# Down products of an FFN's first two groups by seven block products too: tile pairs interleaved, one copy from bank to bank a step, shared column sums

## The chip, the cores and the metric

The kernel runs on the 8 cores of one Trainium2 chip. Each core works on one prompt of 2048 positions and 16 sample tokens, with all weights. The cores exchange nothing. The time is the device time in microseconds of the slowest core.

## The reference

Two layers, and in each: half a SwiGLU FFN, a mixer (a Conformer convolution in layer 0, a short gated convolution in layer 1), and half a SwiGLU FFN again. So there are four FFNs (f = 0 to 3), each with a model width of 1024 and a hidden width of 2816:

```python
def swiglu(x, w_gate, w_up, w_down):
    return (jax.nn.silu(x @ w_gate) * (x @ w_up)) @ w_down

x = x + FFN_RES_WEIGHT * swiglu(rms_norm(x, ffn1_norm[i]), ...)   # FFN_RES_WEIGHT = 0.5
x = x + m                                                          # the mixer
x = x + FFN_RES_WEIGHT * swiglu(rms_norm(x, ffn2_norm[i]), ...)
```

## The kernel before

**Layout.** Features lie on the 128 partitions, tokens on the free axis. `X` is the residual in float32 (8 blocks of 128 features, 2064 tokens), `XN` the normed input in bfloat16, `HB` the hidden activations of one group of blocks. The tokens fall into five tiles: four of 412 columns and a last one of 416 (with the samples). The four equal ones form two pairs, p = 0 (tiles 0, 1) and p = 1 (tiles 2, 3).

**An FFN.** The 22 hidden blocks are worked in three groups of 6, 8 and 8 (`FFN_GROUPS`). In a group, gate and up products fill `HB` two blocks (j, j+1) at a time; then the down stage adds the group's part to X for all 8 output blocks m and 5 tiles. A down product (`"down"`) is n matmuls (n = 6 or 8) into one PSUM bank, and VectorE's update at L1419 computes X = 0.5 * bank + X. The third group's down stage (`tiled_final_stage`) also feeds the next norm.

**Block products.** Gate and up of most pairs of blocks are already computed by seven products of half depth instead of eight (`seven_products`, Strassen's scheme in Winograd's form): the 2x2 blocks of a weight (two depth halves, two output blocks) meet the 2x2 blocks of the input (two depth halves, two tiles of a pair). It needs sums of weight blocks, which POOL makes (`weight_sums`, L1646 to L1651, four for each weight, two sets of room) and sums over columns, which VectorE makes once an FFN (`column_sum`, L1369 to L1380). Sum 1 is made in place, over half of tile n1 in XN. Results are put together in PSUM by ScalarE's copies (L1225) and VectorE's adds (L1395), and gates (L1405). The last tile is always plain (`products`, silu L1215, gate L1356).

**The order of work.** The class `Order` yields one list of steps, and each engine walks the same list and picks its own; what an engine does is in that order, and semaphores name what it waits for. All matmuls of these stages are issued at L922, in the helper `group`. A weight unit (two blocks wide, 6 or 8 deep) lies in one of six slots of a ring; POOL loads the next unit into a slot (`refill`, L1571) when the last product of the old one is done. Banks are taken from a queue of six; `freed` holds the mark behind which a bank is free.

Of the kernel before, what the change touches and what calls it, by code (L numbers as in the profile page):

```python
# [22 lines left out]
KC = 8  # L23
# [68 lines left out]
O_WSUM = O_TSUM + NPAIR * 3 * 4 * TW * 2  # L92
O_ACCB = max(O_SB + 4096, O_QS + 512, O_WSUM + 12 * 1024)
# [94 lines left out]
class Order:  # L188
# [3 lines left out]
    def __init__(self):  # L192
        self.use_banks(6)
        self.next_stat = 0
        self.next_set = 0
        self.sum_set = {}
        self.next_st = 0
        self.later = collections.deque()
        self.sum_bank = {}
# [86 lines left out]
    def first_group(self):  # L286
# [14 lines left out]
        for i, (j, ti) in enumerate(order):  # L301
# [13 lines left out]
            if (j, ti) in ((1, 4), (3, 4), (5, 4)):  # L315
                yield from self.pair_done(0, j, ("products", 0, j, ti))

# [17 lines left out]
    def weight_sums(self, f, j):  # L335
        self.sum_set[f, j] = self.next_set
        self.next_set ^= 1
        yield "weight_sums", f, j, self.sum_set[f, j]

    def seven_products(self, f, j, p):  # L340
        ga, gb, ua, ub, gc, uc = [self.banks.popleft() for _ in range(6)]
        self.banks.extend((gb, ub, ga, gc, ua, uc))
        g = "gate", (ga, gb, gc)
        u = "up", (ua, ub, uc)
        key = f, j, p, self.sum_set[f, j]
        yield ("seven", 1) + g + key
        yield ("first_copy",) + g + key
        yield ("seven", 2) + g + key
        yield ("sum11",) + g + key
        yield ("seven", 1) + u + key  # L350
        yield ("first_copy",) + u + key
        yield ("seven", 2) + u + key
        yield ("sum11",) + u + key
        yield ("quarter", 0, 0, gb, ub, 0) + key
        yield ("seven", 6) + g + key
        yield ("second_copy",) + g + key
        yield ("seven", 5) + g + key
        yield ("seven", 6) + u + key
        yield ("second_copy",) + u + key
        yield ("seven", 7) + g + key  # L360
        yield ("third_copy",) + g + key
        yield ("sum22",) + g + key
        yield ("seven", 5) + u + key
        yield ("seven", 7) + u + key
        yield ("third_copy",) + u + key
        yield ("sum22",) + u + key
        yield ("quarter", 1, 1, gb, ub, 1) + key
        yield ("seven", 4) + g + key
        yield ("quarter_silu", 1, 0, ga, ua, 0) + key
        yield ("seven", 3) + g + key  # L370
        yield ("sum12",) + g + key
        yield ("quarter_silu", 0, 1, gc, uc, 1) + key
        yield ("seven", 4) + u + key
        yield ("quarter_gate", 1, 0, ga, ua, 0) + key
        yield ("seven", 3) + u + key
        yield ("sum12",) + u + key
        yield ("quarter_gate", 0, 1, gc, uc, 1) + key

    def ffn(self, f, hold=3):
        rate = 4 if f == 1 else 2  # L380
        for gi, (j0, n) in enumerate(FFN_GROUPS):
            if f == 0 and gi == 0:
                yield from self.first_group()
            for j in range(j0, j0 + n, 2):
                if f == 0 and gi == 0:
                    continue
                if j + 2 < j0 + n:
                    yield from self.weight_sums(f, j + 2)
                if j == 0:
                    for it, (jj, ti) in enumerate(FIRST_ORDER):  # L390
# [3 lines left out]
                        if 4 <= it < 8:  # L394
                            yield "column_sum", f, 0, it - 4
                    yield from self.pair_done(f, j + 1, ("products", f, j + 1, NT - 1))
                    continue
                yield from self.seven_products(f, j, 0)
                if j > 2:
                    yield from self.seven_products(f, j, 1)  # L400
                for jj in range(2):
                    item = yield from self.products(f, j + jj, NT - 1)
                    yield from self.gate(item)
                    if j == 2:
                        yield "column_sum", f, 1, 2 * jj
                        yield "column_sum", f, 1, 2 * jj + 1
                if j == 2:
                    yield from self.seven_products(f, j, 1)
                    yield from self.pair_done(f, j, ("seven", f, j, 1, "up", 3))
                else:  # L410
                    yield from self.pair_done(f, j, ("products", f, j + 1, NT - 1))
            if gi < len(FFN_GROUPS) - 1:
                for m in range(KC):
# [1430 lines left out]
```

## Time and profile before

| | us |
|---|---|
| median of 3 runs | 2256.21 |
| lowest and highest of them | 2254.77, 2651.85 |
| the profiled execution | 2252.91 |
| its span, slowest core (of 2248.2 to 2251.4) | 2251.4 |

The profile is one execution; its span runs from the first to the last instruction of the slowest core, and 1.5 us of the execution's time lie around it. Times in it are microseconds from the span's start. PE is TensorE's matmul, PEld its weight load, DVE VectorE, ACT ScalarE, POOL GpSimd. "Idle before" an instruction is the time its engine stood still just ahead of it, with what ended that.

### The profile page before, as it was taken

What the parts mean: (1) busy time and instruction counts of PE and PEld (TensorE: products, weight loads), DVE (VectorE), ACT (ScalarE), POOL (GpSimd) and SP (SyncE); (2) the same over time, 40 slices, a digit from 0 to 9 for tenths busy, and PEclk for the clock granted to TensorE, in tenths of its full rate; (3) what the DMA queues carried; (4) which work ended last, traced back from release to release, by engine and by line L of the source; (5) the groups of instructions that cost most, each with busy time, mean ns of one, the idle gap of its engine ahead of it and who ended that gap; (6) DMA issues with size and microseconds to landing.
All of it is one profiled execution on the core that took longest, in us unless ns stands there. A gap on an engine that the chain in (4) does not pass through costs nothing.

```text
span 2251.4 us, 34117 instructions; the slowest of 8 cores (2248.2 to 2251.4 us)
## 1 busy us (share of the span) xinstructions
PE 2225.0 (99%) x13578; PEld 1231.8 (55%) x13578; DVE 1226.9 (54%) x2099; ACT 790.3 (35%) x1492; POOL 805.0 (36%) x756
## 2 busy tenths in 40 slices
PE   8999999999999999999999999999999999999998
PEld 3555555555445555555555555555555555555554
DVE  3365444563578654444565544456655665544446
ACT  4414224442476314214443141344322441330444
POOL 2343043430576343034361332325100552422425
PEclk9999999999999999999999999999999999999999
DMA  9243424257402243323333243331423244333224
GB/s 210 29 57 38 48 29 48 47 71 173 85 2 31 36 57 38 47 29 38 38 46 40 38 49 46 38 38 19 59 38 31 29 52 52 38 38 47 35 32 151
DMA packets 189263, 116.47 MB, mean 52 GB/s; under 512 B 12336, under 2 KB 186576, under 8 KB 189104
## 3 DMA queue, kind: packets, MB, share of 16 engines
q0 software_dynamic: 170048, 90.66, 32.0%
q1 hardware_dynamic: 18512, 22.78, 3.5%
q8 instruction: 107, 1.75, 0.3%
q10 hardware_dynamic: 544, 0.85, 0.1%
q14 instruction: 52, 0.43, 0.1%
HBM read 183.29 MB, written 14.88 MB: 88 GB/s over the span
## 4 chain that ended last, share of the span: by engine, by line
PE 95%; DMA 2%; DVE 1%; POOL 1%; ACT 1%; issue 0%; SPq 0%; DVEq 0%; POOLq 0%; ACTq 0%
PE ps L922 92%; PE ps L1058 2%; DMA arena<-xT 1%; DVE arena L1349 1%; DMA arena<-vb 0%; PE ps L1077 0%; DMA vb<-arena 0%; POOL arena L1607 0%; ACT L1186 0%; POOL arena L1580 0%; DVE arena L1419 0%; DVE arena L1344 0%; ACT arena L1186 0%; SPq L1706 0%; POOL arena L858 0%
## 5 line engine op out<-in xcount | busy, mean ns | idle before, releaser
L922 PE MATMUL ps<-arena 128*128 128x412 bf16 (+1 forms) x12239 | 2141.4, 337 | 3.0 <-DVE arena L1349 2.7
L922 PEld LDWEIGHTS ps<-arena 128*128 128x128 bf16 x12239 | 1192.1, 98 | 952.3 <-DVE arena L1349 7.5
L1225 ACT ACTIVATE arena<-ps 128x412 f32<-128x412 f32 x456 | 234.4, 514 | 669.4 <-PE ps L922 669.4
L1395 DVE TENSOR_TENSOR ps<-arena,ps 128x412 f32<-128x412 f32 x456 | 269.2, 591 | 291.1 <-ACT arena L1225 215.2
L1419 DVE SCALAR_TENSOR_TENSOR arena<-ps,arena 128x412 f32<-128x412 f32 (+1 forms) x479 | 280.5, 587 | 241.0 <-PE ps L922 240.3
L1607 POOL TENSOR_TENSOR arena<-arena 128x412 f32<-128x412 f32 (+3 forms) x222 | 236.3, 1064 | 178.5 <-ACT arena L1161 164.4
L1349 DVE SCALAR_TENSOR_TENSOR arena<-arena,ps 128x412 bf16<-128x412 f32 (+2 forms) x270 | 164.8, 639 | 70.4 <-ACT ps L1190 70.3
L1356 DVE TENSOR_TENSOR arena<-arena,ps 128x416 bf16<-128x416 f32 (+1 forms) x136 | 79.1, 585 | 224.6 <-ACT arena L1215 224.5
L1161 ACT ACTIVATE arena<-arena 128x412 f32<-128x412 f32 (+1 forms) x254 | 135.8, 545 | 177.0 <-DVE arena L1419 115.9
L1571 POOL DMA_DIRECT2D arena<-ffn_w_gate x43 | 38.7, 900 | 444.0 <-PE ps L922 442.4
L1405 DVE TENSOR_TENSOR arena<-arena,ps 128x412 bf16<-128x412 f32 x304 | 176.8, 582 | 24.0 <-ACT arena L1234 0.5
L1234 ACT ACTIVATE arena<-ps 128x412 f32<-128x412 f32 x304 | 147.2, 513 | 82.4 <-DVE ps L1395 82.4
L1215 ACT ACTIVATE arena<-ps 128x416 f32<-128x416 f32 (+1 forms) x136 | 69.9, 516 | 277.3 <-PE ps L922 272.6
L1571 POOL DMA_DIRECT2D arena<-ffn_w_down x48 | 42.2, 881 | 301.7 <-PE ps L922 301.7
L1571 POOL DMA_DIRECT2D arena<-ffn_w_up x43 | 38.1, 886 | 186.4 <-PE ps L922 186.4
L1646 POOL TENSOR_TENSOR arena<-arena 128x512 bf16<-128x512 bf16 x76 | 88.2, 1160 | 26.0 <-DMA arena<-ffn_w_gate 17.4
L1651 POOL TENSOR_TENSOR arena<-arena 128x512 bf16<-128x512 bf16 x76 | 92.3, 1214 | 6.0
L1647 POOL TENSOR_TENSOR arena<-arena 128x512 bf16<-128x512 bf16 x76 | 89.9, 1183 | 0.0
L1649 POOL TENSOR_TENSOR arena<-arena 128x512 bf16<-128x512 bf16 x76 | 89.6, 1179 | 0.0
L1058 PE MATMUL ps<-arena 128*32 128x512 bf16 x1088 | 64.7, 380 | 1.7 <-issue 1.2
L1447 DVE SCALAR_TENSOR_TENSOR arena<-ps,arena 128x412 bf16<-128x412 f32 (+1 forms) x40 | 25.6, 643 | 50.6 <-ACT arena L1242 50.6
L1571 POOL DMA_DIRECT2D arena<-b_w_in x12 | 10.5, 885 | 110.6 <-PE ps L922 110.6
(95 smaller groups left out, 676.6 us busy)
## 6 DMA issues: line engine op xcount, KB each, us to landing
arena<-ffn_w_gate POOLq DMA_DIRECT2D x43, 512.0 KB, 8.2
arena<-ffn_w_up POOLq DMA_DIRECT2D x43, 512.0 KB, 10.0
arena<-ffn_w_down POOLq DMA_DIRECT2D x32, 512.0 KB, 9.5
yT<-arena SPq DMA_DIRECT2D x16, 412.0 KB, 3.3
arena<-ffn_w_down POOLq DMA_DIRECT2D x16, 384.0 KB, 7.6
arena<-a_w_pw POOLq DMA_DIRECT2D x12, 512.0 KB, 14.1
arena<-b_w_in POOLq DMA_DIRECT2D x12, 512.0 KB, 9.2
vb<-arena SPq DMA_DIRECT2D x8, 512.0 KB, 5.7
```

Source lines behind the costliest of these rows:

```text
L922: mm = e.matmul(psum[:, b, 0:w], lhs, rhs, start=(k == 0 and not onto), stop=(k == len(terms) - 1), skip_group_check=onto)
L1058: mm = e.matmul(psum[32 * g:32 * g + 32, b, :], DGW[:, sl * 4 + g, j, :], V4[:, c * 4 + g, VPAD - j:VPAD - j + PW], start=(j == 0), stop=( ...
L1161: e.activation(out=ring[:, 1 + i % nr, 0:w], in_=X[:, m, t0:t0 + w], func=AF.Square)._wait_ge(*must(x_of_norm(n, ti, m))).then_inc(*square ...
L1225: e.activation(out=SQF[:, row, 0:TW], in_=psum[:, ba, 0:TW], func=AF.Copy)._wait_ge(*must(sevened.at(*q, i))).then_inc(*copied.up(*q, n))
L1234: e.activation(out=ST[:, s, 0:TW], in_=psum[:, bg, 0:TW], func=AF.Silu)._wait_ge(*must(ready)).then_inc(*silued.up(f, j + m, ti))
L1349: e.scalar_tensor_tensor(out=dst[:, c, t0:t0 + w], in0=X[:, c, t0:t0 + w], scalar=ccol(NORM_GAIN[n] + c), in1=root_of(n, ti, bank), op0=AL ...
L1395: e.tensor_tensor(out=psum[:, out, 0:TW], in0=SQF[:, row, 0:TW], in1=psum[:, other, 0:TW], op=ALU.add)._wait_ge(*must(ready)).then_inc(*qu ...
L1405: e.tensor_tensor(out=HB[:, jj, t0:t0 + TW], in0=ST[:, s, 0:TW], in1=psum[:, bu, 0:TW], op=ALU.mult)._wait_ge(*must(silued.at(f, j + m, ti ...
L1419: e.scalar_tensor_tensor(out=X[:, m, t0:t0 + w], in0=psum[:, b, 0:w], scalar=0.5, in1=X[:, m, t0:t0 + w], op0=ALU.mult, op1=ALU.add)._wait_ge(
L1571: e.dma_start(out=slot_view(u), in_=unit_source(u)).then_inc(*unit_in[SLOT[u]].up(u))
L1607: e.tensor_tensor(out=out[:, 0:w], in0=other[:, 0:w], in1=mine[:, 0:w], op=ALU.add).then_inc(*added.up(n, ti, m))
L1651: e.tensor_tensor(out=s3, in0=a12, in1=s1, op=ALU.subtract)._wait_ge(*must(weight_summed.at(f, j, kind, 1))).then_inc(*weight_summed.up(f, ...
```

## The change

The down stages of the first two groups of each FFN use the seven products too. The unit is (f, "down", group, mp): output blocks 2 mp and 2 mp + 1, all n hidden blocks. `seven_downs` replaces eight plain products (two blocks, four tiles) by 14 of n/2 matmuls; the last tile stays plain, two products behind them. The two pairs of tiles are interleaved. The first product's bank is copied once by ScalarE into a second bank (`down_clone`); products 2 and 6 are accumulated onto the copy and onto the original. There are no adds between banks: VectorE adds parts of banks to X, six updates a pair (`down_add`), and later products into the same bank wait until the update has read it. In the names of the updates, 11 and 12 are the first output block in tiles n0 and n1, 21 and 22 the second.

```diff
+    def seven_downs(self, f, gi, mp):
+        a0, b0, a1, b1, c0, c1 = [self.banks.popleft() for _ in range(6)]
+        self.banks.extend((b0, b1, c0, a0, c1, a1))
...
+        for i, p, after in ((1, 0, "clone"), (1, 1, "clone"), (5, 0, "22c"), (2, 0, "11"), (6, 0, "12a"), (5, 1, "22c"), (2, 1, "11"),
+                            (6, 1, "12a"), (7, 0, "22a"), (3, 0, "12c"), (7, 1, "22a"), (4, 0, "21"), (3, 1, "12c"), (4, 1, "21")):
+            yield from self.seven(i, unit, banks[p], gi, p)
+            yield "down_clone" if after == "clone" else "down_add", unit, gi, mp, p, banks[p], after
+            if mp == 3:
+                if i == 6:
+                    self.x_sums(f, gi + 1, p, (2,))
+                if i == 4:
+                    self.x_sums(f, gi + 1, p, (4,))
+            if (i, p) in ((6, 1), (3, 0), (4, 0), (4, 1)):
+                yield from self.spare(1)
```

What a product waits for beside its operands and a free bank, and the update:

```diff
+                    ready = {2: [cloned.at(unit, p)], 6: [cloned.at(unit, p)], 7: [part_added.at(unit, p, "12a")],
+                             4: [updated.at(FFN_FIRST_UPDATE[f] + gi, 2 * unit[-1] + 1, 2 * p + 1)], 3: [part_added.at(unit, p, "22c")]}.get(i, [])
...
+                b = {"11": bb, "22c": bc, "12c": bc}.get(part, ba)
+                ready = sevened.at(unit, p, {"11": 2, "22c": 5, "12c": 3, "12a": 6, "22a": 7, "21": 4}[part])
+                before = {"12c": part_added.at(unit, p, "12a"), "22a": part_added.at(unit, p, "22c")}.get(part, x_before(upd, m, ti))
...
+                e.scalar_tensor_tensor(out=X[:, m, t0:t0 + TW], in0=psum[:, b, 0:TW], scalar=0.5, in1=X[:, m, t0:t0 + TW],
+                                       op0=ALU.mult, op1=ALU.add)._wait_ge(*must(ready)).then_inc(*done[0])
...
+                e.activation(out=psum[:, bb, 0:TW], in_=psum[:, ba, 0:TW], func=AF.Copy)._wait_ge(
+                    *must(sevened.at(unit, p, 1))).then_inc(*cloned.up(unit, p))
```

**Sums over columns.** The down products need four sums over H for each pair and group (`h_sum`, n/2 blocks of 412 columns, sum 1 in place in `HB`). They share room with sums 2 and 4 of the normed input (`x_sum`), which therefore are made again for the next group in the fourth step of the down stage; sums 1 and 3 of XN stay. The sums go through a queue, `aside`, and are put between other steps of VectorE one or a few at a time:

```diff
+    def spare(self, n):
+        for _ in range(n):
+            if self.aside:
+                self.made.add(self.aside[0])
+                yield self.aside.popleft()
...
                 yield from self.seven_products(f, j, 0)
                 if j > 2:
-                    yield from self.seven_products(f, j, 1)
+                    if not last and j + 2 == j0 + n:
+                        self.h_sums(f, gi, 0)
+                    yield from self.seven_products(f, j, 1, release=True)
+                    if not last and j + 2 == j0 + n:
+                        self.h_sums(f, gi, 1)
                 for jj in range(2):
                     item = yield from self.products(f, j + jj, NT - 1)
                     yield from self.gate(item)
...
+                    yield from self.spare(3)
...
+            if not last:
+                yield from self.spare(8)
+                for mp in range(4):
+                    yield from self.seven_downs(f, gi, mp)
+                    for m in (2 * mp, 2 * mp + 1):
+                        yield "down", f, gi, m, NT - 1, self.bank()
+                        yield from self.spare(1)
+                        if f == 0 and gi == 0 and m < 4:
+                            self.x_sums(0, 0, m // 2, ((3, 1)[m % 2],))
+                    yield from self.next_sums()
+                    yield "refill", (f, "down", j0, mp), ("down", f, gi, 2 * mp + 1, NT - 1)
+                yield from self.spare(8)
```

**Sums of weights.** They are now made unit by unit, three units ahead, in three places (one of them in the root's buffer `RS`); a place is free when product 3 of the second pair of the unit in it is done (`place_read`). Down units have such sums too. `seven_products` has room for three sums of VectorE (`spare(1)` behind its first gate, behind the second and at its end), and with `release=True` for the weight sums of two further units, at the end of gate's and of up's products.

Where VectorE's instructions stand at the end of the second group of FFN 0, before. L1405 are gates of block products, L1356 of the last tile, L1419 the updates of X:

```order
L1395 TENSOR_TENSOR ps<-arena,ps 128x412
L1405 TENSOR_TENSOR arena<-arena,ps 128x412
L1356 TENSOR_TENSOR arena<-arena,ps 128x416 x2
L1419 SCALAR_TENSOR_TENSOR arena<-ps,arena 128x412 x4
L1419 SCALAR_TENSOR_TENSOR arena<-ps,arena 128x416
```

The same place in the changed kernel. L1554 and L1471 are the gates, L1514 the sums over H, L1528 the updates behind block products, L1568 those behind plain ones:

```order
L1554 TENSOR_TENSOR arena<-arena,ps 128x412
L1514 TENSOR_TENSOR arena<-arena 128x1648
L1471 TENSOR_TENSOR arena<-arena,ps 128x416
L1514 TENSOR_TENSOR arena<-arena 128x1648 x2
L1514 TENSOR_TENSOR arena<-arena 128x4x412
L1471 TENSOR_TENSOR arena<-arena,ps 128x416
L1514 TENSOR_TENSOR arena<-arena 128x1648 x2
L1528 SCALAR_TENSOR_TENSOR arena<-ps,arena 128x412 x12
L1568 SCALAR_TENSOR_TENSOR arena<-ps,arena 128x416 x2
```

Six sums over H (the last two of the first pair and all four of the second) have come between the last block product's gate and the first update: one ahead of the last tile's two gates, three between them, two behind. A step now has twelve updates in a row.

The fourth step of that down stage in the changed kernel (before, it is updates alone; L1493 are sums of the normed input):

```order
L1528 SCALAR_TENSOR_TENSOR arena<-ps,arena 128x412 x6
L1493 TENSOR_TENSOR arena<-arena 128x1648
L1528 SCALAR_TENSOR_TENSOR arena<-ps,arena 128x412 x2
L1493 TENSOR_TENSOR arena<-arena 128x1648
L1528 SCALAR_TENSOR_TENSOR arena<-ps,arena 128x412 x2
L1493 TENSOR_TENSOR arena<-arena 128x1648
L1528 SCALAR_TENSOR_TENSOR arena<-ps,arena 128x412 x2
L1493 TENSOR_TENSOR arena<-arena 128x1648
L1568 SCALAR_TENSOR_TENSOR arena<-ps,arena 128x416 x2
```

The first two of these sums stand ahead of the updates that the fourth products wait for.

FFN 0's first group has plain pairs only. There VectorE has, between the last gates and the first twelve updates, all eight sums over H:

```order
L1471 TENSOR_TENSOR arena<-arena,ps 128x416 x2
L1514 TENSOR_TENSOR arena<-arena 128x1236
L1514 TENSOR_TENSOR arena<-arena 128x3x412
L1514 TENSOR_TENSOR arena<-arena 128x1236 x3
L1514 TENSOR_TENSOR arena<-arena 128x3x412
L1514 TENSOR_TENSOR arena<-arena 128x1236 x2
L1528 SCALAR_TENSOR_TENSOR arena<-ps,arena 128x412 x12
```

## Rows read from the trace of the kernel before

**Rows 1.** The page: busy time of each engine; the granted clock in 40 slices.
```profile
PE 2225.0 (99%) x13578; PEld 1231.8 (55%) x13578; DVE 1226.9 (54%) x2099; ACT 790.3 (35%) x1492; POOL 805.0 (36%) x756
...
PEclk9999999999999999999999999999999999999999
```

**Rows 2.** TensorE's waits (matmul and weight load): total us, times, longest us.
```profile
PEld ps L922 <- DVE arena L1349: 7.5, 15, 1.3
...
PE ps L953 <- ACT arena L1140: 8.5, 5, 5.8
PE ps L922 <- DVE arena L1349: 2.7, 10, 0.9
```

**Rows 3.** Timeline, DVE, FFN 0's first down stage: start, us, line, count, idle before.
```profile
112.08 0.59 DVE L1356 TENSOR_TENSOR arena<-arena,ps 128x416 bf16<-128x416 f32 x1 [2.23 <-ACT arena L1215]
...
114.67 0.59 DVE L1419 SCALAR_TENSOR_TENSOR arena<-ps,arena 128x412 f32<-128x412 f32 x1 [0.46 <-PE ps L922]
115.71 0.59 DVE L1419 SCALAR_TENSOR_TENSOR arena<-ps,arena 128x412 f32<-128x412 f32 x1 [0.46 <-PE ps L922]
```

**Rows 4.** Timeline of a down stage with eight matmuls a product, all engines.
```profile
290.04 2.60 PE L922 MATMUL ps<-arena 128*128 128x412 bf16 x14
290.21 2.19 PEld L922 LDWEIGHTS ps<-arena 128*128 128x128 bf16 x13
...
290.41 0.59 DVE L1419 SCALAR_TENSOR_TENSOR arena<-ps,arena 128x412 f32<-128x412 f32 x1 [0.80 <-PE ps L922]
...
291.80 0.59 DVE L1419 SCALAR_TENSOR_TENSOR arena<-ps,arena 128x412 f32<-128x412 f32 x1 [0.81 <-PE ps L922]
```

**Rows 5.** Timeline of weight loads that wait for VectorE, at 83 us.
```profile
82.71 1.76 DVE L1349 SCALAR_TENSOR_TENSOR arena<-arena,ps 128x416 bf16<-128x416 f32 x3
...
84.52 0.64 PEld L922 LDWEIGHTS ps<-arena 128*128 128x128 bf16 x5 [0.46 <-DVE arena L1349]
```

**Rows 6.** Groups by form: an update of X; a copy out of PSUM.
```profile
L1419 DVE SCALAR_TENSOR_TENSOR arena<-ps,arena 128x412 f32<-128x412 f32 x384 | 224.5, 586 | 195.3 <-PE ps L922 194.9
...
L1225 ACT ACTIVATE arena<-ps 128x412 f32<-128x412 f32 x456 | 234.4, 514 | 669.4 <-PE ps L922 669.4
```

**Rows 7.** Two of the column sums' four lines: ns min/median/max, first to last start.
```profile
L1369 DVE TENSOR_TENSOR arena<-arena x8: 1008/1077/2408, 117.3 to 1847.1; 128x1648 bf16<-128x1648 bf16 x8
L1380 DVE TENSOR_TENSOR arena<-arena x8: 1005/1017/1471, 133.0 to 1850.9; 128x1648 bf16<-128x1648 bf16 x8
```

**Rows 8.** Timeline of POOL, its sums of weights alone and beside VectorE's.
```profile
134.15 1.17 POOL L1646 TENSOR_TENSOR arena<-arena 128x512 bf16<-128x512 bf16 x1
135.27 1.15 POOL L1647 TENSOR_TENSOR arena<-arena 128x512 bf16<-128x512 bf16 x1
...
733.71 1.15 POOL L1649 TENSOR_TENSOR arena<-arena 128x512 bf16<-128x512 bf16 x1
734.93 1.81 POOL L1651 TENSOR_TENSOR arena<-arena 128x512 bf16<-128x512 bf16 x1
```

**Rows 9.** Timeline of DVE: a column sum beside POOL's; four updates queued.
```profile
734.26 1.47 DVE L1374 TENSOR_TENSOR arena<-arena 128x1648 bf16<-128x1648 bf16 x1
...
140.55 2.06 DVE L1419 SCALAR_TENSOR_TENSOR arena<-ps,arena 128x412 f32<-128x412 f32 x4
```

**Rows 10.** Timeline of DVE, end of block products and the last tile's gates.
```profile
329.51 0.59 DVE L1395 TENSOR_TENSOR ps<-arena,ps 128x412 f32<-128x412 f32 x1
330.20 0.58 DVE L1405 TENSOR_TENSOR arena<-arena,ps 128x412 bf16<-128x412 f32 x1
332.87 0.59 DVE L1356 TENSOR_TENSOR arena<-arena,ps 128x416 bf16<-128x416 f32 x1 [2.08 <-ACT arena L1215]
335.68 0.59 DVE L1356 TENSOR_TENSOR arena<-arena,ps 128x416 bf16<-128x416 f32 x1 [2.23 <-ACT arena L1215]
```

**Rows 11.** TensorE at the start: timeline; window of 10 to 20 us, PEclk behind POOL.
```profile
16.56 3.63 PE L922 MATMUL ps<-arena 128*128 128x412 bf16 x10 [0.20 <-DVE arena L1349]
...
10.00:20.00 10.00, 7.36 (x27) 2.67 (x26) 4.53 (x8) 3.12 (x4) 7.40 (x9) 0.83 1.24 234
```

More of the change, by code:

```diff
@@ L333, in tiled_final_stage, with plain_pair, start_sums @@
         self.queue_norm(nxt, NT - 1)
[L335 to L340, printed above, removed]
+    def plain_pair(self, f, j):
+        return j < (6 if f == 0 else 2)
+    def start_sums(self, f):
+        assert not self.sums_ahead
+        self.nsum = 0
+        for gi, (j0, n) in enumerate(FFN_GROUPS):
+            for j in range(j0, j0 + n, 2):
+                if not self.plain_pair(f, j):
+                    self.sums_ahead.extend([(f, "gate", j), (f, "up", j)])
+            if gi < len(FFN_GROUPS) - 1:
+                self.sums_ahead.extend((f, "down", j0, mp) for mp in range(4))
@@ new lines, in seven, with seven_products @@
+    def seven(self, i, unit, banks, gi, p):
+        f = unit[0]
+        if i in (1, 5, 6, 7, 4):
+            kind = "h_sum" if unit[1] == "down" else "x_sum"
+            for need in {5: [1], 6: [2], 7: [3], 4: [4]}.get(i, []):
+                assert (kind, f, 0 if kind == "x_sum" and need in (1, 3) else gi, p, need) in self.made
+        yield "seven", i, unit, banks, gi, p, self.sum_place[unit]
+    def seven_products(self, f, j, p, release=False):
+        gi = sum(j >= j0 for j0, _ in FFN_GROUPS) - 1
@@ new lines, in tensor @@
+                    marks = [weight_summed.at(unit, 1), summed_at[2]]
+                else:
+                    b, left, right = ba, weight_sum(place, 2, r), columns[3]
+                    marks = [weight_summed.at(unit, 2), summed_at[3]]
+                group(b, TW, [(left[:, k, :], right[:, k, :], marks + ready if k == 0 else []) for k in range(r)],
+                      sevened.up(unit, p, i), onto=i in (3, 4, 6, 7) or kind == "down" and i == 2)
+                if kind == "down" and i == 4:
+                    upd = FFN_FIRST_UPDATE[f] + gi
+                    m = 2 * unit[3]
+                    freed[ba] = updated.at(upd, m + 1, 2 * p)
+                    freed[bb] = updated.at(upd, m, 2 * p)
+                    freed[bc] = updated.at(upd, m, 2 * p + 1)
+                elif kind != "down" and i == 3:
+                    by = silued if kind == "gate" else gated
+                    freed[ba] = by.at(f, j + 1, 2 * p)
+                    freed[bb] = by.at(f, j + 1, 2 * p + 1)
+                    freed[bc] = by.at(f, j, 2 * p + 1)
@@ L1653, in gpsimd @@
-                set_read[s] = sevened.at(f, j, 1, "up", 3)
+                r = dict(FFN_GROUPS)[j] // 2 if kind == "down" else 4
+                wv = slot_view(unit)
+                s0, s1, s2, s3 = (weight_sum(place, i, r) for i in range(4))
+                a11, a21 = wv[:, 0:r, 0:128], wv[:, 0:r, 128:256]
+                a12, a22 = wv[:, r:2 * r, 0:128], wv[:, r:2 * r, 128:256]
+                e.tensor_tensor(out=s0, in0=a21, in1=a22, op=ALU.add).then_inc(*weight_summed.up(unit, 0))
+                e.tensor_tensor(out=s2, in0=a11, in1=a21, op=ALU.subtract).then_inc(*weight_summed.up(unit, 2))
```

341 lines of the change are left out of this document (198 added, 143 removed).

## The prediction

> **What bounds the kernel now.** I read the page first, then TensorE's waits, then the timeline of the stages that the change rewrites. The page shows a busy matmul engine for 99% of a span of 2251.4 us, the granted clock at nine tenths or more in every slice (its upper level, 2.4 GHz), and VectorE (DVE) at 54%, POOL at 36% [rows 1]. A busy matmul engine is not yet one without stalls, so the list of waits matters: TensorE's largest waits are for the first input squares and the first norm (8.5, 7.5 and 2.7 us), at the start of the program. None is for L1419, the update of X after a down product, nor for the sums of the block products [rows 2]. So in the stages in question the time is the number of matmuls times their spacing. The spacing follows from the updates after six matmuls each: they start 1.04 us apart (114.67, 115.71), that is 0.174 us a matmul; with eight it is 1.39 us, again 0.174 [rows 3, 4]. Every matmul removed is worth that, until something else comes late. The work behind it has slack today: between two updates VectorE waits 0.46 us for TensorE with six matmuls, 0.81 us with eight [rows 3, 4].
>
> **What is removed.** A step of two output blocks and two pairs of tiles took 8n matmuls (n is 6 or 8) and takes 14 products of n/2, so 7n. Four steps a group save 24 or 32, the two groups 56, four FFNs 224 matmuls: 224 x 0.174 = 39.0 us. That is the ceiling, 1.7%; a measurement of this kernel tells about 2% from no change, so even the ceiling stays inside it.
>
> **What is added, and where it lies.** ScalarE gets a copy from bank to bank for each pair and step (64 a whole FFN). A copy of that size out of PSUM takes 0.514 us [rows 6]; none goes into PSUM, and I take 0.52; ScalarE has nothing else in a down stage of these groups. POOL gets 128 more sums of weights (four for each of 32 blocks) at 1.15 us with a spacing of 1.12 [rows 8], so up to 4.5 us in a step of 9.4 us or more, plus 0.87 us for a transfer's issue: covered. Their result is wanted two blocks later. VectorE gets 64 sums over columns of H and 32 more over columns of the normed input. The nearest rows are today's column sums, 1.01 us at the least, which I take for one alone, and up to 2.41 [rows 7]; for three rows instead of four I take three quarters, 0.78 with the fixed part. These sums are where the price is, since VectorE's queue is in order and each update now holds up a product.
>
> **One step without sums.** Times are from the step's start. A product of three matmuls takes 0.523 us. An update starts 0.20 us after its group could be followed by the next: groups of 0.174 us spacing from 290.04 end at 290.21 and 291.60, and the updates start at 290.41 and 291.80 [rows 4]. It takes 0.587 us [rows 6], and TensorE starts 0.05 us after the VectorE work that it waits for (82.71 + 1.76 = 84.47, weights load at 84.52) [rows 5]. So a product that waits for an update needs 0.84 us, and each of the three critical ones (the second pair's seventh product and both fourth ones) has two products in between, 1.05 us: slack 0.20 us. Queued updates follow each other at 0.495 us (four in 2.06 us) [rows 9], under 0.523. The copy needs 0.20 + 0.52 + 0.05 = 0.77 of 1.05 us. So three steps of four cost nothing, with little to spare; in groups of eight (0.70 us a product) there is more.
>
> **The fourth step.** Sums of the normed input stand behind the sixth, eighth and later updates of it, since the down stage overwrote them. In a group of six the sum starts at 4.83, so the update 22a of the first pair starts at 5.75 and ends at 6.34: its fourth product, due at 5.76, starts at 6.39 (0.63 late). The next sum brings the second pair's 22a to end at 8.25 where its fourth product is due at 7.43: 0.87 more. Together 1.5 us, in groups of eight 0.1 + 0.5 = 0.6. Four each: 8.4 us. In FFN 0 a sum also stands at that place in the second and third step of the first group, 0.65 us each: 1.3 us.
>
> **The start of a down stage.** Here the sums over H of the second pair must follow its last gate, among the two gates of the last tile, and the stage's first updates queue behind them. From the end of the block products (T) today's gates start at T+3.56 and T+6.37 (332.87 and 335.68; the sum at 329.51 starts 0.20 behind T) [rows 10]; the down stage starts at T+5.6. The third update (12a), which frees the bank for the ninth product, must be done at T+9.8 in groups of six, T+11.2 in groups of eight. POOL at that time makes eight sums of weights. Where both engines sum, today's rows show them taking turns: VectorE's sum from 734.26 to 735.73 starts to move when POOL's ends at 734.86, POOL's next, begun at 734.93, takes 1.81 instead of 1.15, and a round of one sum of each lasts 0.87 + 1.01 = 1.88 us [rows 8, 9].
> The Trainium skill (SBUF — State Buffer, Terms) says of the port pair that VectorE and GpSimd share: "Lock-allocated, exclusive, held for the full instruction". The rows agree with this; with sharing of any lesser kind the sum would be that of the second case below.
> With turns, in groups of eight, the sums end between T+11.8 and T+12.9 and 12a at T+13.3 to T+14.4: late by 2.2 to 3.2 us with the small waits before it, I take 2.7. In groups of six (0.65 + 0.75 a round) 12a ends at T+11.7, 1.9 us late, and the same once more at the second pair, 0.4: 2.35 us. In FFN 0's first group, whose pairs are plain, all eight sums stand in one row behind the last gate [rows 3]. The third product waits 1.9 us for the first in-place sum, the fifth 0.4, the second pair's fifth 3.6, and 12a's reader 2.1: 8.0 us. In all 8.0 + 3 x 2.35 + 4 x 2.7 = 25.9 us.
>
> **The sum.** -39.0 + 8.4 + 1.3 + 25.9 = -3.4 us. Against the profiled execution (2252.9 us, of which the span is 2251.4) this gives 2249.5; the median of the runs lies 3.3 us above that execution, so 2252.8 us. Bounds: if no sum met another (VectorE's at 1.01 us each), the starts would cost 5.9 + 3 x 0.9 + 4 x 0.1 = 9.0 us instead of 25.9, so 2236. If each of some 30 sums that meet POOL's took the 2.41 us of the worst row [rows 7] and not 1.88 or 1.4, some 20 us would come on top, 2273; the median of that line is 1.08, so this end is far.
>
> **Rivals.**
> 1. *The saving mostly arrives.* The sums miss POOL's, or POOL's start later than I place them. For: the medians of two of today's lines of column sums are 1.08 and 1.02 us [rows 7], so many meet nothing. Against: POOL's two sets are released by the last block products, just ahead. Time 2236, or 2228 if the fourth steps are free too.
> 2. *Slower than before: the updates don't keep TensorE's pace.* Place: the twelve updates in a row of each step of a group of six. Two queued VectorE operations of which the second waits for the first stand 0.69 us apart (329.51, 330.20) [rows 10]; an update of the same X block waits for an earlier one. At a spacing of 0.69 the ninth update ends at 1.77 + 8 x 0.69 + 0.64 = 7.93 us and the fourteenth product, due at 6.80, is 1.2 us late, in 16 steps 18.5 us: 2271. It decides from 0.55 us a piece. Against: the two updates of a block are two or more places apart in the queue, and updates in a row go at 0.495.
> 3. *The clock falls.* In FFN 0 TensorE stands still for up to 3.6 us. At the program's start, where it worked 7.4 of 10 us, ten matmuls took 3.63 us, 0.36 apiece, and the granted clock was 0.83 for the stretch [rows 11]. A few us at the lower level (1.2 GHz) cost as many again: 2256, inside my own range.
> 4. *The weight sums come late.* With turns POOL's sums for the third block end near T+12, their use starts near T+26; I see no room for it.
>
> **Chances.** My case 0.55, the first rival 0.28, the second 0.10, the clock or POOL 0.07. The range 2233 to 2268 holds my case, the lower bound of the first and most of the way to the second. More than 2% faster lies under 2211, beyond the ceiling: 0.01. Over 2% slower lies above 2301, only if several of these came together: 0.03.
>
> **What would show it.** Matmuls of the main line fall from 12239 by 224. If I am right, TensorE has waits for VectorE of some 35 us that were not there: for the updates (mostly at the first and the last step of a down stage) and for the sums over H; the steps between run at 9.4 and 12.6 us; sums of VectorE during POOL's take 1.4 us and more. I am wrong if the starts show under 1 us of waits, if each step loses time in its second half, or if TensorE waits for POOL.

## The result and the profile after

| | before | changed |
|---|---|---|
| time, us | 2256.21 | 2268.2 and 2269.5 |
| ratio to before, with its interval | | 1.0056 (1.0032 to 1.0081), that is 2268.8 |
| span of the profiled execution, slowest core | 2251.4 | 2266.6 |

The change makes the kernel slower by 0.56%, 12.6 us, where I had forecast 3.4 us less; 2268.8 lies 0.8 us above my range and well within 2% of no change. In three of the changed kernel's five runs one or both dies ran at a lower clock for long stretches, so its time, like all times from here on, is taken from the undisturbed runs.

The cores, which ran within 3.2 us of each other before, now differ by 8.3 us, and the granted clock differs with them (span and mean granted TensorE clock of the fastest and the slowest core):

```profile
core 2: 2258.3 us, clock 0.995
...
core 5: 2266.6 us, clock 0.993
```

The page of the changed kernel, the engines and two groups that the change touches (us busy and mean ns of one, then idle time before them and what ended it):

```profile
PE 2204.8 (97%) x13354; PEld 1209.9 (53%) x13354; DVE 1393.3 (61%) x2319; ACT 822.1 (36%) x1556; POOL 968.8 (43%) x884
...
L1014 PE MATMUL ps<-arena 128*128 128x412 bf16 (+1 forms) x12015 | 2118.2, 338 | 38.7 <-DVE arena L1528 24.8
...
L1341 ACT ACTIVATE ps<-ps 128x412 f32<-128x412 f32 x64 | 31.9, 499 | 285.0 <-PE ps L1014 284.6
```

TensorE works 20.2 us less than in [rows 1] (2204.8 against 2225.0, where busy time also counts the slower matmuls below), yet the span is 15.2 us longer: 97% busy instead of 99%. The 224 matmuls are gone (12015 of the main line). Its waits now name what was on no list in [rows 2]: L1528, the updates, L1514, the sums over H, and L1471, the last tile's gates (TensorE's waits for VectorE: total us, times, longest us):

```profile
PEld ps L1014 <- DVE arena L1528: 39.9, 43, 2.9
...
PE ps L1014 <- DVE arena L1528: 24.8, 26, 2.5
...
PEld ps L1014 <- DVE arena L1471: 8.2, 8, 1.4
...
PE ps L1014 <- DVE arena L1514: 5.8, 2, 4.9
```

A wait may be listed for the weight load and again for the matmul behind it, so these lines aren't added up. For the size I take the starts of TensorE's matmuls: what two neighbours stand further apart than 0.175 us, counted where they are over 0.22 us apart. (A record lasts some 0.34 us, and the next matmul may start 0.175 behind it, so an idle time in a row is 0.16 less than this excess.) Summed over the slowest core that is 20.5 us before and 74.7 after; -39.0 + 54.2 = +15.2, the difference of the spans. What this leaves out, the smaller spacings and the time before the first matmul and behind the last, moves by 1 us or less each and nearly cancels. So to within about 1 us the loss is all in stalls and slow matmuls of TensorE.

**The start of FFN 0's first down stage** (timeline, PE: start, us, line, count, idle before):

```profile
117.08 3.01 PE L1014 MATMUL ps<-arena 128*128 128x412 bf16 x9 [4.92 <-DVE arena L1514]
120.95 1.74 PE L1014 MATMUL ps<-arena 128*128 128x412 bf16 x9 [0.85 <-DVE arena L1514]
124.25 1.22 PE L1014 MATMUL ps<-arena 128*128 128x412 bf16 x6 [1.55 <-DVE arena L1528]
125.73 2.45 PE L1014 MATMUL ps<-arena 128*128 128x412 bf16 x13 [0.26 <-DVE arena L1528]
```

The four waits come to 5.1 + 1.0 + 1.7 + 0.4 = 8.2 us. And the nine matmuls behind the first take 3.01 us, 0.33 apiece, the nine behind the second 1.74, 0.175 apiece: the clock fell. On VectorE and on POOL at that time (timelines; the eight sums over H stand in one row, L1795 to L1799 are POOL's sums of weights):

```profile
112.21 10.50 DVE L1514 TENSOR_TENSOR arena<-arena 128x1236 bf16<-128x1236 bf16 x8
```

```profile
112.72 0.89 POOL L1720 DMA_DIRECT2D arena<-ffn_w_up  x1
113.61 0.94 POOL L1795 TENSOR_TENSOR arena<-arena 128x384 bf16<-128x384 bf16 x1
114.48 0.93 POOL L1796 TENSOR_TENSOR arena<-arena 128x384 bf16<-128x384 bf16 x1
115.35 0.92 POOL L1797 TENSOR_TENSOR arena<-arena 128x384 bf16<-128x384 bf16 x1
116.35 1.36 POOL L1799 TENSOR_TENSOR arena<-arena 128x384 bf16<-128x384 bf16 x1
```

and the eight and their like by line (ns, minimum, median, maximum):

```profile
L1514 DVE TENSOR_TENSOR arena<-arena x64: 796/1324/3830, 112.2 to 2047.6; 128x1236 bf16<-128x1236 bf16 x32, 128x1648 bf16<-128x1648 bf16 x32
```

The longest of the 64, 3.83 us, is the second of these eight: from 113.1 to 116.9 it stands through a transfer's issue and three sums of POOL, and moves in the gap before L1799. It takes 3.82 to 3.83 on all eight cores. It isn't the only one that lost more than one turn. Of the sums of the normed input, 1.01 us alone, three took 2.50, 2.51 and 2.84 us (ns, minimum, median, maximum):

```profile
L1493 DVE TENSOR_TENSOR arena<-arena x60: 997/1006/2840, 130.7 to 2097.4; 128x1648 bf16<-128x1648 bf16 x60
```

Each of the three stands through the rest of one sum of POOL's and a whole further one, and all four moved only in the gap before L1799, the one of POOL's four sums that waits for the sum just ahead of it.

**The start of a second group's down stage**, where all four cost alike; FFN 0's (PE, then DVE, then POOL):

```profile
266.88 2.27 PE L1014 MATMUL ps<-arena 128*128 128x412 bf16 x12 [1.03 <-DVE arena L1471]
271.64 13.55 PE L1014 MATMUL ps<-arena 128*128 128x412 bf16 x76 [2.49 <-DVE arena L1528]
```

```profile
255.72 1.85 DVE L1514 TENSOR_TENSOR arena<-arena 128x1648 bf16<-128x1648 bf16 x1
...
259.16 0.58 DVE L1554 TENSOR_TENSOR arena<-arena,ps 128x412 bf16<-128x412 f32 x1
259.66 1.01 DVE L1514 TENSOR_TENSOR arena<-arena 128x1648 bf16<-128x1648 bf16 x1
260.59 0.58 DVE L1471 TENSOR_TENSOR arena<-arena,ps 128x416 bf16<-128x416 f32 x1
261.09 5.24 DVE L1514 TENSOR_TENSOR arena<-arena 128x1648 bf16<-128x1648 bf16 x3
266.25 0.57 DVE L1471 TENSOR_TENSOR arena<-arena,ps 128x416 bf16<-128x416 f32 x1
266.75 3.35 DVE L1514 TENSOR_TENSOR arena<-arena 128x1648 bf16<-128x1648 bf16 x2
270.02 6.70 DVE L1528 SCALAR_TENSOR_TENSOR arena<-ps,arena 128x412 f32<-128x412 f32 x12
```

```profile
261.65 1.92 POOL L1795 TENSOR_TENSOR arena<-arena 128x512 bf16<-128x512 bf16 x1
```

Both engines pay at each turn: three sums of VectorE take 5.24 us instead of 3 x 1.01, POOL's 1.92 instead of 1.15. TensorE waits 1.2 us for the last gate, L1471, and 2.65 us for the third update: 3.85 us in all. The 76 matmuls behind them run 13.55 us with no more than 0.07 us of stall, so steps without sums cost nothing.

**The clock** (windows of core 5: us, PE, PEld, DVE, ACT and POOL busy, granted clock, DMA):

```profile
113.00:123.00 10.00, 4.75 (x18) 1.98 (x18) 9.37 (x9) 0.00 (x0) 4.63 (x5) 0.83 0.99 103
...
604.00:611.00 7.00, 4.58 (x60) 1.84 (x56) 4.24 (x6) 3.34 (x5) 3.61 (x3) 0.77 0.02 4
...
953.00:960.00 7.00, 4.89 (x19) 2.34 (x20) 5.41 (x11) 0.00 (x0) 1.44 (x2) 0.76 0.77 94
```

Core 5 falls to the lower level (1.2 GHz) seven times between its start and its end: in the first or second group's down stage of every FFN, and once in the mixer (604 us); core 0 falls twice. Before, no core fell there at all. All cores have the same stalls, but not all fall behind each. Nor need a stall be long for it. In the first group's down stage of FFN 1 TensorE's waits are 0.42, 1.74 and 0.43 us, and behind the last of them core 5 falls (PE):

```profile
809.20 4.11 PE L1014 MATMUL ps<-arena 128*128 128x412 bf16 x13 [0.26 <-DVE arena L1528]
```

Five more such falls stand behind the same three waits in FFN 1 to 3, on cores 1, 4, 5, 6 and 7.

### The profile page after: what moved, and what is told of

It is laid out like the page before. It is cut to its first block, busy times and chain, and to the rows that moved or that the text cites. A ratio compares the mean times of both kernels' runs of the same rounds, so it can differ in the third digit from the quotient of the medians.

```text
span 2266.6 us, 34455 instructions; the slowest of 8 cores (2258.3 to 2266.6 us)
## 1 busy us (share of the span) xinstructions
PE 2204.8 (97%) x13354; PEld 1209.9 (53%) x13354; DVE 1393.3 (61%) x2319; ACT 822.1 (36%) x1556; POOL 968.8 (43%) x884
## 3 DMA queue, kind: packets, MB, share of 16 engines
q8 instruction: 106, 1.74, 0.3%
## 4 chain that ended last, share of the span: by engine, by line
PE 87%; DVE 7%; DMA 2%; issue 2%; ACT 1%; POOL 1%; SPq 0%; DVEq 0%; POOLq 0%; ACTq 0%
PE ps L1014 85%; DVE arena L1514 3%; PE ps L1169 2%; DVE arena L1528 2%; DMA arena<-xT 1%; DVE arena L1464 1%; DVE ps L1544 1%; DVE arena L1554 1%; DMA arena<-vb 0%; PE ps L1188 0%; DMA vb<-arena 0%; DVE arena L1493 0%; ACT L1297 0%; POOL arena L1729 0%; ACT arena L1336 0%
## 5 line engine op out<-in xcount | busy, mean ns | idle before, releaser
L1014 PE MATMUL ps<-arena 128*128 128x412 bf16 (+1 forms) x12015 | 2118.2, 338 | 38.7 <-DVE arena L1528 24.8
L1014 PEld LDWEIGHTS ps<-arena 128*128 128x128 bf16 x12015 | 1169.0, 98 | 988.0 <-DVE arena L1528 39.9
L1795 POOL TENSOR_TENSOR arena<-arena 128x512 bf16<-128x512 bf16 (+1 forms) x108 | 125.8, 1165 | 696.3 <-PE ps L1014 675.5
L1528 DVE SCALAR_TENSOR_TENSOR arena<-ps,arena 128x412 f32<-128x412 f32 x384 | 209.6, 582 | 48.2 <-PE ps L1014 35.1
L1471 DVE TENSOR_TENSOR arena<-arena,ps 128x416 bf16<-128x416 f32 (+1 forms) x136 | 78.8, 583 | 193.7 <-ACT arena L1326 193.7
L1554 DVE TENSOR_TENSOR arena<-arena,ps 128x412 bf16<-128x412 f32 x304 | 176.7, 581 | 24.8 <-DVE ps L1544 1.4
L1568 DVE SCALAR_TENSOR_TENSOR arena<-ps,arena 128x412 f32<-128x412 f32 (+1 forms) x223 | 129.3, 584 | 80.3 <-PE ps L1014 80.0
L1796 POOL TENSOR_TENSOR arena<-arena 128x512 bf16<-128x512 bf16 (+1 forms) x108 | 136.7, 1266 | 0.0
L1799 POOL TENSOR_TENSOR arena<-arena 128x512 bf16<-128x512 bf16 (+1 forms) x108 | 132.1, 1223 | 8.5
L1341 ACT ACTIVATE ps<-ps 128x412 f32<-128x412 f32 x64 | 31.9, 499 | 285.0 <-PE ps L1014 284.6
L1797 POOL TENSOR_TENSOR arena<-arena 128x512 bf16<-128x512 bf16 (+1 forms) x108 | 133.1, 1233 | 0.0
L1514 DVE TENSOR_TENSOR arena<-arena 128x1236 bf16<-128x1236 bf16 (+1 forms) x64 | 85.4, 1344 | 2.1
L1493 DVE TENSOR_TENSOR arena<-arena 128x1648 bf16<-128x1648 bf16 x60 | 72.5, 1209 | 0.0
## 6 DMA issues: line engine op xcount, KB each, us to landing
arena<-a_w_pw POOLq DMA_DIRECT2D x12, 512.0 KB, 13.9
```

The lines of the kernel that those rows point to most:

```text
L1014: mm = e.matmul(psum[:, b, 0:w], lhs, rhs, start=(k == 0 and not onto), stop=(k == len(terms) - 1), skip_group_check=onto)
L1514: e.tensor_tensor(out=h_sum(p, i, r), in0=one, in1=two, op=ALU.subtract).then_inc(*h_summed.up(f, gi, p, i))
L1528: e.scalar_tensor_tensor(out=X[:, m, t0:t0 + TW], in0=psum[:, b, 0:TW], scalar=0.5, in1=X[:, m, t0:t0 + TW], op0=ALU.mult, op1=ALU.add)._w ...
L1554: e.tensor_tensor(out=HB[:, jj, t0:t0 + TW], in0=ST[:, s, 0:TW], in1=psum[:, bu, 0:TW], op=ALU.mult)._wait_ge(*must(silued.at(f, j + m, ti ...
L1796: e.tensor_tensor(out=s2, in0=a11, in1=a21, op=ALU.subtract).then_inc(*weight_summed.up(unit, 2))
L1797: e.tensor_tensor(out=s1, in0=s0, in1=a11, op=ALU.subtract)._wait_ge(*must(weight_summed.at(unit, 0))).then_inc(*weight_summed.up(unit, 1))
```

## The experiments

In one batch four kernels were built on the changed one. The kernel before had a median of 2253.5 us on that chip; 1.0056 times this, 2266.1, is what the changed kernel is set at there (it did not run beside them, and the interval of the ratio is 5.5 us to either side).

**e1_pool_behind.** POOL's sums of weights for a group's second down unit, and with them the third's behind it, wait until the H sums are done (in FFN 0's first group the third's alone), and stand later in POOL's order; nothing else changes.

```diff
+                if kind == "down" and unit[3] == (2 if (f, j) == (0, 0) else 1):
+                    for x in new(h_summed.at(f, [j0 for j0, _ in FFN_GROUPS].index(j), 1, 4)):
+                        e.wait_ge(*x)
...
-                    yield from self.seven_products(f, j, 1, release=True)
+                    yield from self.seven_products(f, j, 1, release=last or j + 2 < j0 + n)
...
+                    if not last and j + 2 == j0 + n:
+                        yield from self.next_sums()
+                        yield from self.next_sums()
```

> POOL makes the weight sums of a group's second and third down unit (in FFN 0's first group: of the third) only when VectorE has made its last sum over H; nothing else moves. Theory A (the starts of the down stages are dear because the two engines take turns at the port): the sums over H fall to 1.01 us (eight blocks) and 0.80 us (six), TensorE's stall at the start of a second group from 3.85 us to under 0.5, of a first group of FFN 1 to 3 from 2.6 to about 1.0, in FFN 0 from 8.2 to about 6, and the clock stays up outside FFN 0: 4 x 3.5 + 3 x 1.6 + 2 = 21 us of stalls and 2 to 8 us of clock less than the changed kernel's 2269, so 2240 to 2246. Rival (VectorE's queue alone is too long, POOL does not matter): the stalls fall by under 0.5 us each, 2262 or more.

Measured: 2234.7 us, 0.9915 (0.9896 to 0.9935) of before, 31 us under the changed kernel. The same place as above, on TensorE, VectorE and POOL:

```profile
249.79 35.43 PE L1017 MATMUL ps<-arena 128*128 128x412 bf16 x201
```

```profile
259.10 3.06 DVE L1517 TENSOR_TENSOR arena<-arena 128x1648 bf16<-128x1648 bf16 x3
262.07 0.58 DVE L1474 TENSOR_TENSOR arena<-arena,ps 128x416 bf16<-128x416 f32 x1
262.57 2.13 DVE L1517 TENSOR_TENSOR arena<-arena 128x1648 bf16<-128x1648 bf16 x2
```

```profile
264.91 1.15 POOL L1801 TENSOR_TENSOR arena<-arena 128x512 bf16<-128x512 bf16 x1 [1.44 <-DVE arena L1517]
```

The three sums take 3.06 us instead of 5.24, with the same code on the same data, and 201 matmuls run through the place of both stalls. So it was the meeting of the two engines, and nothing in the sums themselves. The stalls: second groups 0.07 us each instead of 3.85, first groups of FFN 1 to 3 0.75 instead of 2.58, FFN 0 6.0 instead of 8.2 (my bound without meetings was 5.9); together 22.8 us less. The fourth steps stay at 1.55 and 0.67. None of the 64 sums over H takes more than 1.02 us now. The rest of the 31 goes with the clock: of eight cores only core 7 falls, once. Removing 23 us of stalls removed some 9 us more, with the 5.5 us of the reference to either side.

**e2_first_group.** In FFN 0's first group, each pair's sums over H are put right behind its gates (the third also waits for a norm's sums, whose room it takes).

```diff
-        self.h_sums(0, 0, 0)
-        self.h_sums(0, 0, 1)
+            if i == 18:
+                self.h_sums(0, 0, 0)
+            if i == 25:
+                self.h_sums(0, 0, 1)
+            yield from self.spare(1 if i < 25 else 2)
```

> In FFN 0's first group the eight sums over H are put between the gates of the last pair of blocks instead of behind the last gate. Theory A: the 8.2 us of stalls at 112 to 126 us go to under 0.5, and the fall of the clock near 117 us with them (about 1.7 us): 2259 to 2261 against 2269. Rival (the sums delay the gates, and the stall only moves ahead into the products): 2266 or more, with waits of TensorE for the gates near 100 us.

Measured: 2254.9 us, 1.0006 (0.9996 to 1.0017), 11 us under the changed kernel. VectorE now makes them two by two in the gaps between gates, and no stall is left at the start of that stage (DVE, then PE):

```profile
106.76 1.71 DVE L1520 TENSOR_TENSOR arena<-arena 128x1236 bf16<-128x1236 bf16 x2
```

```profile
99.75 26.60 PE L1017 MATMUL ps<-arena 128*128 128x412 bf16 x151
```

The stall was 8.2 us; the fall of the clock behind it, which all cores had, went with it. Later falls stayed (two to four a core).

**e3_x_later.** The sums of the normed input move from the fourth step's inside to behind it.

```diff
-            if (i, p) in ((6, 1), (3, 0), (4, 0), (4, 1)):
+            if (i, p) == (4, 1):
                 yield from self.spare(1)
...
-                yield from self.spare(8)
```

> The sums of the normed input in the fourth down step are put behind the last update of the block products, behind the last tile's updates and into the next group's first block products, instead of behind the sixth, eighth and tenth updates. Theory A (their place among the updates costs 1.5 us in groups of six, 0.67 in groups of eight): the pairs of stalls of 0.69 and 0.86 us and of 0.17 and 0.50 us go, and the 0.88 and 0.69 us of steps one and two of FFN 0: 10 us, 2259. Rival (they now run beside POOL's weight sums, take 1.4 us or more and make the next group's block products wait): waits of TensorE for L1493 or for L1544 of about 1 us each at 8 places, 2266 or more.

Measured: 2252.2 us, 0.9992 (0.9981 to 1.0004), 14 us under the changed kernel. Fourth step of FFN 0's first group in the changed kernel (PE), and here:

```profile
156.92 1.22 PE L1014 MATMUL ps<-arena 128*128 128x412 bf16 x6 [0.53 <-DVE arena L1528]
158.84 1.40 PE L1014 MATMUL ps<-arena 128*128 128x412 bf16 x7 [0.69 <-DVE arena L1528]
```

```profile
147.80 16.43 PE L1013 MATMUL ps<-arena 128*128 128x416 bf16 x92
```

Fourth steps go from 1.55 to 0.17 us at most, from 0.67 to none, and both stalls inside FFN 0's earlier steps go too; the starts are as they were. The stalls removed are some 9.8 us; more time went than that, though the 5.5 us of the reference leave it open, and the cores fell one to four times, where in the changed kernel it is two to seven.

**e4_all_three.** The three edits together.

> The edits of the three kernels before together. If their effects add and the clock falls only behind such stalls: 39 us of matmuls saved against the kernel before, about 3 us of stalls left at the first groups of FFN 1 to 3, no fall of the clock between the start and the end: 2220 to 2226, faster than both kernels by about 1.4% and 2%. Rival for the clock (it falls because of the new pattern of products, not of the stalls): falls remain at the down stages, 2230 or more.

Measured: 2219.6 us, 0.9846 (0.9827 to 0.9866) of before: 33.9 us faster, of a ceiling of 39. TensorE's waits for the updates and for gates (the last was there before, [rows 2]):

```profile
PEld ps L1019 <- DVE arena L1536: 7.1, 19, 0.7
...
PE ps L1019 <- DVE arena L1469: 2.7, 10, 0.9
```

All cores end between 2213.3 and 2215.4 us with a clock of 0.997 or 0.998, and none falls between start and end. The excess of starts is 21.0 us, as before the change. The three singles gain 31.4 + 11.2 + 13.9 = 56.5 us, together they gain 46.5. That they overlap fits the clock, since each takes away falls that another would have taken too; an error of the 2266.1 would show in the same way, and I can't part the two. The four expectations counted from 2269 us, 3 us more than the changed kernel is set at here, and the times came out 5, 4, 7 and under 1 us below them.

**Stops of known length.** Three kernels on the kernel before ask what a stop of TensorE costs by itself, with no change of pattern: ahead of a product in each FFN's second down stage it waits for a row of n additions, each waiting for the one before, on VectorE (they write where nothing reads). The rule of places:

```diff
+HOLDS = {0: 1, 2: 3}
...
+                        if gi == 1 and m == 0 and ti in HOLDS:
+                            yield "hold", f, ti
...
+            elif what == "hold":
+                for x in new(held.at(*a, HOLDS[a[1]] - 1)):
+                    e.wait_ge(*x)
```

e6_short_holds has `{0: 1}`, e7_long_hold `{2: 5}`.

> The kernel before, with two stops of TensorE added in the down stage of each FFN's second group: it waits for one idle VectorE add of 412 columns behind the first product and for three in a row behind the third (1.3 and 2.7 us without work, 2.8 us of matmuls between), which copies the stalls of the changed kernel in that place and nothing else of it. Theory A (the falls of the clock come from the stalls): 4 x 4.0 = 16 us of stalls, and on most cores falls to half the clock for 3.4 us behind one or more of the four, 1.7 us each: 18 to 23 us over the kernel before. Rival (they come from the new pattern of products or copies): 16 us and the granted clock full behind the stops.

> The kernel before with the first of those stops alone, 1.3 us. Theory A: 4 x 1.3 = 5 us over the kernel before and no fall of the clock, as behind the stalls of 1.5 us in all that e1 kept in each fourth step. Rival: falls here too, 8 us or more.

> The kernel before with one stop behind the third product that is as long as the two together (five adds in a row, about 4.1 us). Theory A (what counts is how long TensorE has nothing to do in a short stretch): falls behind more of the stops than with two holds, on nearly every core: 16 us of stalls and 3 to 7 us of clock, 19 to 23 over the kernel before. Rival (the switching on and off counts, and one stop is milder than two): fewer falls than with two holds.

The kernel before had a median of 2253.2 us on that chip.

| | stops in each FFN | idle in all | time over before |
|---|---|---|---|
| e6 | 1.43 us | 5.7 us | 6.3 us, 1.0026 (1.0012 to 1.0040) |
| e5 | 1.43 and 2.81 us | 17.0 us | some 20.7 us (2273.8 and 2274.0; no interval) |
| e7 | 4.19 us | 16.8 us | 26.9 us, 1.0120 (1.0091 to 1.0149) |

The stops as TensorE shows them, and the stretch of 259 to 266 us, for e6, e5 and e7 in this order (timeline, then windows as above):

```profile
256.59 15.69 PE L926 MATMUL ps<-arena 128*128 128x412 bf16 x89 [1.26 <-DVE arena L1370]
```

```profile
259.00:266.00 7.00, 7.00 (x42) 3.90 (x40) 2.94 (x5) 0.00 (x0) 0.00 (x0) 1.00 1.09 126
```

```profile
256.47 2.95 PE L926 MATMUL ps<-arena 128*128 128x412 bf16 x16 [1.26 <-DVE arena L1370]
262.07 10.11 PE L926 MATMUL ps<-arena 128*128 128x412 bf16 x57 [2.65 <-DVE arena L1370]
```

```profile
259.00:266.00 7.00, 4.35 (x26) 2.28 (x25) 3.43 (x6) 0.00 (x0) 0.00 (x0) 1.00 1.10 135
945.00:952.00 7.00, 5.89 (x25) 2.90 (x26) 2.04 (x4) 0.00 (x0) 0.00 (x0) 0.76 0.74 94
```

```profile
261.54 10.70 PE L926 MATMUL ps<-arena 128*128 128x412 bf16 x44 [4.03 <-DVE arena L1370]
```

```profile
259.00:266.00 7.00, 4.46 (x14) 1.97 (x15) 2.66 (x5) 0.00 (x0) 0.00 (x0) 0.61 0.70 79
```

Short stops cost what they last, and no core falls in an FFN. With the two stops this core keeps its clock at 259 us and loses it at 945 (0.76): the same stop, and only sometimes a fall. Over the eight cores it is one to three falls in the four FFNs. Behind the long stop every core falls each time, and 44 matmuls take 10.70 us instead of 7.8. I had expected one long stop to be no dearer than two (19 to 23 us); that failed. Equal idle time cost 3.7 us beyond itself in the one case, 10.1 in the other. The interval of e7's ratio alone would not part them, but its cores (2274.6 to 2277.8 us) are all slower than those of e5 (2266.5 to 2272.4).

**e8_pool_gaps.** The changed kernel, with POOL's four sums of a unit in another order and each waiting for the one before, so that it has a gap before each and not only before the last.

```diff
-                e.tensor_tensor(out=s2, in0=a11, in1=a21, op=ALU.subtract).then_inc(*weight_summed.up(unit, 2))
                 e.tensor_tensor(out=s1, in0=s0, in1=a11, op=ALU.subtract)._wait_ge(
                     *must(weight_summed.at(unit, 0))).then_inc(*weight_summed.up(unit, 1))
+                e.tensor_tensor(out=s2, in0=a11, in1=a21, op=ALU.subtract)._wait_ge(
+                    *must(weight_summed.at(unit, 1))).then_inc(*weight_summed.up(unit, 2))
                 e.tensor_tensor(out=s3, in0=a12, in1=s1, op=ALU.subtract)._wait_ge(
-                    *must(weight_summed.at(unit, 1))).then_inc(*weight_summed.up(unit, 3))
+                    *must(weight_summed.at(unit, 2))).then_inc(*weight_summed.up(unit, 3))
```

> The changed kernel, with POOL's four sums of a weight in the order 0, 1, 2, 3, each waiting for the one before (now 0, 2, then 1 and 3 with waits for 0 and 1), so that POOL leaves a short gap behind each. Theory A (a waiting VectorE sum gets the port only where POOL pauses): the sum over H of 3.83 us in FFN 0's first group falls to about 1.7, TensorE's first stall there from 5.1 to 3, and nowhere is a VectorE sum over 2 us: 2 to 3 us faster than the changed kernel. Rival (POOL loses the port after each sum anyway, and the long one comes from the transfers it issued just before): the 3.83 us stay within 0.5.

Measured: 1.0055 (1.0038 to 1.0073), the changed kernel's own ratio. Core 2 (sums over H by line, then TensorE):

```profile
L1514 DVE TENSOR_TENSOR arena<-arena x64: 795/1359/2115, 111.8 to 2043.1; 128x1236 bf16<-128x1236 bf16 x32, 128x1648 bf16<-128x1648 bf16 x32
```

```profile
114.94 3.25 PE L1014 MATMUL ps<-arena 128*128 128x412 bf16 x9 [3.21 <-DVE arena L1514]
120.03 1.74 PE L1014 MATMUL ps<-arena 128*128 128x412 bf16 x9 [1.85 <-DVE arena L1514]
```

The sum of 3.83 us is gone (2.11 at most), and so are those of 2.5 to 2.8 us over the normed input (1.86 at most). It is not the transfer's issue that makes the long one, as the rival had it: here too the sum begins, at 112.68, while POOL issues one (until 113.18). But the 2 to 3 us that I had expected to gain did not come. The first stall shrinks from 5.1 to 3.4 us, but the second grows from 1.0 to 2.2, and the four waits come to 7.7 us instead of 8.2, for the row of eight sums ends only 0.5 us sooner. Gaps in POOL's row change who waits, and hardly what the two rows cost together; e1, which parts them, gets that back (its row of eight lasts 6.96 us instead of 10.50).

## Why the prediction failed, step by step

- **The ceiling, right.** 224 matmuls, 39.0 us. The accounts of the changed kernel close with it, and e4 reaches 34 of it.
- **Copies and steps without sums, right.** The copy takes 0.499 us (0.52 taken). No stall stands in the steps between. Updates in a row go at 0.49 us in groups of six (eleven in 5.51 us on VectorE from 122.62), where rival 2 needed 0.55: it is refuted. POOL's sums were never waited for: rival 4 is too. Rival 1, that the sums miss each other, did not hold; e1, where the sums over H do, lies 18.8 us under the kernel before, close to the 20 us that this rival's 2236 stood for.
- **The fourth steps, right in size.** 8.9 us against 8.4, and 1.6 against 1.3 in FFN 0's second and third step.
- **The starts, right in mechanism, one term too small.** FFN 0's first group 8.2 us against 8.0, though otherwise split: I had its third product wait 1.9 us and the second pair 3.6, and the one sum of 3.83 us moved most of it to the third product, which waited 5.1. That the total fits all the same is in part luck. First groups of the others 2.58 against 2.35. The mis-sized term is "late by 2.2 to 3.2 us ... I take 2.7": it measured 3.85, four times, 4.6 us in all. Counting back from 265.7, where the first stall begins, over 52 matmuls, T is 256.6. The last block product's gate stands at T + 2.6 (259.16) where before it is at T + 0.9 [rows 10]: two of the first pair's sums stand ahead of it, which I had let run free, and one of them met POOL too (1.85 us). That meeting is about half of the delay: in e1, where the sum takes 1.01, the gate stands at T + 1.7. So the sums ended at T + 13.5 and not by T + 12.9. All stalls together are 41.8 us (8.9 + 1.6 + 31.3) instead of 35.6.
- **The clock, the step that failed.** Of the 54.2 us of excess 12.4 are left on core 5: some 9.5 of slow matmuls in the FFNs and 2.9 in the mixer. My sum had none. The 6.2 us of stalls too many would alone have given 2259, inside my range; it is the clock that carried the time out of it. I saw the fall in [rows 11], but applied it to FFN 0 alone, as a rival of "2256, inside my own range" with a chance of 0.07 that it shared with POOL. The profile already had what was needed: I had forecast stalls of 2 to 3 us at the start of every down stage, and the rows at the program's start show what the clock does behind such gaps. e5 and e7 show that stops alone bring it, e6 that single ones of 1.43 us don't, and e1, e2 and e4 that it goes when they go. The mixer's fall on core 5 is of another kind. It follows a wait of 2.6 us for a transfer (1.4 on the slowest core before), so 1.2 of the 2.9 us are that wait and some 1.8 slow matmuls: one or two cores have it in e5, e6 and e7 too, though nothing was stopped there, and none in e1 to e4. That it belongs to the change is not shown, and why the transfer is late stays open, as does why core 4 waited 3.7 us there and kept its clock.
- **How they add up.** 6.2 us of stalls and the 12.4 us just named are 18.6 us, which is the profiled miss (-3.4 forecast, +15.2 found). The times themselves put it at 16 us.
- **The port between VectorE and POOL.** The rows above (5.24 us for three sums of VectorE's, 1.92 for one of POOL's) and e1 (3.06 and 1.15) agree that the two exclude each other. The Trainium skill (SBUF — State Buffer, Terms) says that the loser "fully blocks"; by that, and by a turn for each, a sum of VectorE's could cost at most one of POOL's more. The 3.83 us, and the three sums of 2.5 to 2.8, show it lose more than one turn in a row. Why it does in these four places and not in the others stays open: e8 shows only that gaps between POOL's sums end it.

## What to carry to other kernels

In an in-order queue, work that nobody waits for soon must not stand ahead of the updates that free TensorE's banks, and VectorE and POOL shouldn't each have a row of sums at that moment: parting them in time was worth some 31 us here, putting sums into gaps or behind the step 11 and 14. Price stalls of TensorE, single ones of two us or more and also shorter ones close together, at more than their length: single stops of 1.4 us cost about their length, those of 2.8 a third more (each stood close behind one of 1.4), those of 4.2 more than half again. The saving was real all along: the same change with these three placements beats the kernel before by 1.5%.

## What the runs showed of the hardware

- A VectorE sum of 0.8 us took 3.83 us beside a row of POOL's, on all eight cores alike, and three of 1.01 us took 2.5 to 2.8; all four moved in the gap before the sum of POOL's that waits for its predecessor. The other sums beside POOL's lost at most one turn (1.96 us at the most).
- The same stop of 2.8 us brings the lower clock on one core and not on another, or in one FFN and not in the next, so cores with identical work end 8.3 us apart (in e4 2.1 us).
- Waits of 0.42, 1.74 and 0.43 us close together brought a fall on some cores, single stops of 1.43 us on none.
- With stops of 4.2 us, 16.8 us of idle time cost 26.9.
